# One place more between the parts of a page step in latent attention's head loop

### What is the reference?

```python
def attend_prompt(ql, qp, c, kpe):          # blocks of 128 queries, 8 heads
    s = (ql @ c + qp @ kpe) * SM_SCALE      # causal
    p = softmax(where(k_pos <= q_pos, s, -inf))
    return p @ c

def attend_paged(pt, ql, qp, cn, kn, ckv_pool, kpe_pool):   # one of 8 samples
    cp = ckv_pool[pt].reshape(-1, KV_LORA)  # 4096 rows
    kp = kpe_pool[pt].reshape(-1, QK_ROPE)
    s_past = (ql @ cp + qp @ kp) * SM_SCALE
    s_new = where(causal, (ql @ cn + qp @ kn) * SM_SCALE, -inf)
    p = softmax(concat([s_past, s_new]))
    return p[..., :n_past] @ cp + p[..., n_past:] @ cn
```

### What was edited?

The three parts of a page step stand two places apart in the head loop. Of step c = 4t+1, the scores are at place 1, the turn at place 3 and the value product at place 5 (before: 1, 2 and 4); the next two steps follow three places later each. The last value product of an even tile leaves the loop and is taken ahead of the next tile's first scores; in an odd tile it stays at place 9. Within a place TensorE now takes the parts of the page step right behind the head's scores, then the value product of head i-2, then the turn of head i-1; before, the order was scores, turn, value product, page step. ScalarE and VectorE take the lists at the same point of a place as before.

```diff
         def steps_before(t, what):
 
-            return [(what, step(4 * t))]
+            late = [("v", step(4 * t - 1))] if what == "s" and 4 * t % JB else []
+            return late + [(what, step(4 * t))]
 
         def steps_after(t, i):
 
             c, at = 4 * t + 1 + (i - 1) // 3, (i - 1) % 3
             if i < 1:
                 return []
-            if i == 9:
-                out = [("v", step(4 * t + 3))]
-                if (4 * t + 4) % JB == 0:
-                    out.append(("end", t // 2))
-                    if t == 1:
-                        out += [("s", STEPS), ("t", STEPS), ("v", STEPS)]
-                return out
             if at == 0:
-                return ([("v", step(c - 1))] if i > 1 else []) + [("s", step(c))]
-            return [("t", step(c))] if at == 1 else []
+                return [("s", step(c))]
+            if at == 1:
+                return [("v", step(c - 1))] if i > 2 else []
+            out = [("t", step(c))]
+            if i == 9 and (4 * t + 4) % JB == 0:
+                out += [("v", step(c)), ("end", t // 2)]
+                if t == 1:
+                    out += [("s", STEPS), ("t", STEPS), ("v", STEPS)]
+            return out
...
                             mmul(bank[:, 2 + i % 2, 0:n_k], qT[:, i, :], KT[:, i, 0:n_k], start=True, stop=True).then_inc(sc, 1)
+                        take(steps_after(t, i))
+                        if i >= 2:
+                            h, n = i - 2, H * t + i - 2
+                            pe.wait_ge(pt_kept, n + 1)
+                            for k in range(t + 1):
+                                mm = mmul(bank[:, 1, h * 64:(h + 1) * 64], probT[:, h % 2, k * P:(k + 1) * P], Vs[:, k, h * 64:(h + 1) * 64],
+                                          start=k == 0, stop=k == t)
+                            mm.then_inc(pv, 1)
                         if 1 <= i <= H:
...
                             mm.then_inc(pt, 1)
-                        if i >= 2:
-                            h, n = i - 2, H * t + i - 2
-                            pe.wait_ge(pt_kept, n + 1)
-                            for k in range(t + 1):
-                                mm = mmul(bank[:, 1, h * 64:(h + 1) * 64], probT[:, h % 2, k * P:(k + 1) * P], Vs[:, k, h * 64:(h + 1) * 64],
-                                          start=k == 0, stop=k == t)
-                            mm.then_inc(pv, 1)
-                        take(steps_after(t, i))
```

### What does the profiler show before the change?

The page is one execution under the profiler, slowest core; times in us unless marked ns, Lnnn a source line. Parts: engine busy times, 40 slices in busy tenths (PEclk is TensorE's granted clock), DMA queues, the critical chain, the costliest instruction groups (busy, mean ns, idle before and its releaser), DMA issues. The chain is left out here.

```text
span 4131.2 us, 48571 instructions
## 1 busy us (share of the span) xinstructions
PE 3708.4 (90%) x17208; PEld 2787.9 (67%) x17208; DVE 2485.7 (60%) x5442; ACT 991.0 (24%) x2784; POOL 1425.4 (35%) x1140
## 2 busy tenths in 40 slices
PE   9798967877999979989999889968999799899998
PEld 4487863545777767777777645547777677677776
DVE  0155543332698898874555523356988988855556
ACT  0123202222122255531101022212222555310100
POOL 0021111110043566565555100000336666555552
PEclk9899887888999989999999999989999899899999
DMA  3100038875487999999999675423889999999996
GB/s 137 45 13 21 26 113 248 252 245 157 175 344 287 371 402 416 416 403 380 391 400 390 258 257 197 159 82 144 316 304 357 400 416 416 407 395 393 390 395 256
DMA packets 363464, 1154.23 MB, mean 279 GB/s; under 512 B 30657, under 2 KB 154321, under 8 KB 335256
## 3 DMA queue, kind: packets, MB, share of 16 engines
q0 software_dynamic: 156848, 570.79, 35.6%
q1 hardware_dynamic: 180584, 511.13, 33.5%
q10 hardware_dynamic: 25792, 69.21, 4.4%
HBM read 1084.98 MB, written 61.52 MB: 278 GB/s over the span
## 5 line engine op out<-in xcount | busy, mean ns | idle before, releaser
L2141 POOL DMA_INDIRECT peer_ru<-in_u_rows,peer_expert x512 | 763.3, 1491 | 1535.8 <-DVE peer_dot L2459 753.7
L2225 PE MATMUL peer_bank<-peer_xT,peer_u 128*128 128x288 f32 x4096 | 1035.4, 410 | 0.0
L2225 PEld LDWEIGHTS peer_bank<-peer_xT,peer_u 128*128 128x128 f32 x4096 | 778.0, 193 | 207.2 <-issue 0.8
L2459 DVE CUSTOM_DVE_ANT_0 peer_ru<-peer_ru,x 128x1024 f32<-128x1024 f32 x512 | 626.4, 1224 | 451.3 <-PE peer_bank L2280 417.5
L2449 DVE SCALAR_TENSOR_TENSOR y<-peer_rv,peer_weight,y 128x1024 f32<-128x1024 f32 x512 | 658.7, 1287 | 91.7 <-issue 51.7
L2149 POOL DMA_INDIRECT peer_rv<-in_v_rows,peer_expert x512 | 530.9, 1037 | 231.6 <-issue 144.4
L2280 PE MATMUL peer_bank<-peer_u 128*128 128x288 f32 x1408 | 359.3, 418 | 38.3 <-DMA peer_u<-in_v 38.3
L2302 ACT ACTIVATE peer_act_g<-peer_dot 128x1 f32<-128x1 f32 x512 | 103.3, 202 | 1098.0 <-DVE peer_dot L2459 1090.3
L2280 PEld LDWEIGHTS peer_bank<-peer_u 128*128 128x128 f32 x1408 | 275.2, 196 | 120.3 <-DMA peer_u<-in_v 42.6
L2280 PE MATMUL peer_bank<-region 128*128 128x288 f32 x1408 | 345.0, 406 | 0.0
L2280 PEld LDWEIGHTS peer_bank<-region 128*128 128x128 f32 x1408 | 267.5, 190 | 73.9
(11 more groups left out here) (531 smaller groups left out, 4752.1 us busy)
## 6 DMA issues: line engine op xcount, KB each, us to landing
peer_u<-in_uT SPq DMA_DIRECT2D x128, 1024.0 KB, 8.7
peer_u<-in_v SPq DMA_DIRECT2D x32, 2048.0 KB, 12.3
region<-in_v SPq DMA_DIRECT2D x32, 2048.0 KB, 12.6
held<-in_w_in_o SPq DMA_DIRECT2D x30, 1792.0 KB, 7.3
held<-in_wq SPq DMA_DIRECT2D x16, 2048.0 KB, 9.1
mla_keys<-in_keysT SPq DMA_DIRECT2D x176, 144.0 KB, 4.9
scratch_early<-peer_hidden ACTq DMA_DIRECT2D x44, 576.0 KB
scratch_grids<-region ACTq DMA_DIRECT2D x24, 1056.0 KB, 9.4
```

Source lines behind the costliest of these rows:

```text
L2141: pool.indirect_dma_start(ru[:, n % U_ROWS, :], None, u_rows, bass.IndirectOffsetOnAxis(ap=expert[:, T, k:k + 1], axis=0)).then_inc(ru_in[ ...
L2225: mm = mmul(bank[:, UNIT_BANKS[i], 0:TD], u[:, h % URING, i % 2, k, :], xT[:, k, :], start=k == 0, stop=k == KD - 1)
L2459: V.tensor_tensor_reduce(r, r, x[:, T, :], 1.0, 0.0, ALU.mult, ALU.add, dot[:, n:n + 1]).then_inc(dot_ok, 1)
```

### How fast was the old version?

| | |
|---|---|
| median of 3 runs | 4132.95 us (4126.1 to 4141.3) |
| profiled execution, own time | 4132.94 us |
| profiled execution, span | 4131.2 us |
| TensorE matmuls busy | 3708.4 us (90%) |
| VectorE busy | 2485.7 us (60%) |
| ScalarE busy | 991.0 us (24%) |
| GpSimd busy | 1425.4 us (35%) |
| page scores, L1318, first matmul in the head loops | 660.96 us from the span's start |

### Did it help?

Run time went up by 0.56%.

The changed kernel took 4154.6 us (median of 14 runs, 4140.1 to 4176.45) and the kernel before 4129.94 us (median of 14 runs, 4121.88 to 4141.3). The ratio is 1.0056, 95% interval 1.0040 to 1.0071, so it is slower by about 24 us.

A forecast was written before the change was run, and what follows sets the result against it. It took TensorE in the head loops to be held in turn by ScalarE's exponentials and by page keys not landed. About -20 us and +12 us gave -8 us: 4125 us, 8 times in 10 between 4110 and 4139 us.

The forecast's parts named there:

- What the change was to save: In the head loops, some 20 us of TensorE's waits for ScalarE's exponentials, at most 27.5 us, was to go.
- The 8 us of gain: Whole kernel: about -20 us of waits for exponentials and +12 us of waits for keys, in sum -8 us.
- Keys take back part of it: A loop's second scores meet the same key landing with a longer wait: some 12 us more, from 12.0 us before.
- The step that failed: Page values in the head loops are asked for later but also needed later; keys may land sooner; no size given.
- The other side: Displaced value products purely add, late values stall TensorE each tile: four times 3.55 us, about 4147 us; over-0.5%-slower chance 0.04.
- a better clock: Value products leaving the loops may run at a tile's start in 1.93, not 3.55 us: under 2 us each, twice.

### Why was the prediction wrong?

The prediction was 4125 us, 8 times in 10 between 4110 and 4139 us, and 84% for no change. The change was slower: 4154.6 us against 4129.94 us, ratio 1.0056 (1.0040 to 1.0071).

**The main cause.** The change moves the value product of a page step behind the next step's scores. That product is what frees the ring of page values: six units, where each step reads four, so two gathers (indirect loads of page values, issued by GpSimd) of every step can be issued only after the value product of the step before. At the end of a head loop those gathers used to run while TensorE did the last scores. Now they start after these scores, and TensorE stands idle until they land: 7.78 us in tile 1, where it was 0.84 us. Waits for page values rose from 4.0 to 25.2 us. From the samples' first scores to the end of the last loop (the stretch) TensorE's idle time grew from 74.0 to 101.9 us. With the value products inside the loops alone put back ahead of the scores, the kernel took 4132.39 us, a ratio of 0.9999 (0.9981 to 1.0017), and waited for values no more. With the new places alone, and the old order of TensorE's work within a place, the ratio was 1.0075 (1.0050 to 1.0100), with 20.2 us of waits for values. With the new order within a place alone, and the old places, it was 1.0002 (0.9987 to 1.0018). So the late value products are shown to be the cause; how much of the 24 us comes by the late gathers, and how much by TensorE waiting for keys with the value product now behind the scores, is not shown.

**What the change was to save: right in the waits.** The prediction wanted some 20 us of waits for ScalarE's exponentials gone. They, with the new waits for its copies, fell from 34.9 to 16.9 us, by 18.0 us. The 8 us of gain that it expected in the end did not show even with the value products put back (0.9999, 0.9981 to 1.0017).

**Keys take back part of it: right, but mis-sized.** The prediction put 12 us more of waits for page keys on it: the second scores of a loop would meet the same landing with a longer wait, as the value product no longer stands ahead of them. In tile 1 these scores began 13.1 us after the first scores' end before and 13.4 us after, and their wait went from 2.12 to 7.88 us, as said. But it counted only that place; waits for keys rose by 26.6 us, from 17.0 to 43.6 us, as the third scores wait too (5.24 us in tile 1, where they did not wait before).

**The step that failed** is "Page values are asked for later, but are also needed later, so keys may land a little sooner". By it the later value products were to cost no wait for values. Both are later, but not by the same amount: the next to last value product of a loop went from place 7 to place 8, while the last one stays at place 9 in odd tiles and goes just ahead of the next tile's first scores in even ones. Of the 25.2 us of waits for values, 24.2 us stand at this last one. At the end of tile 1's loop 6.8 us lay between the end of one value product and the start of the next before, covered by the scores (2.8 us), turns and a head's products, and 9.1 us after, of which 7.78 us were a wait. The prediction's sum had no term for values. The measured one is 21.2 us, and with the terms of keys and exponentials it gives -18.0 + 26.6 + 21.2 = +29.8 us of waits, against 23.9 us more in the stretch; TensorE's matmuls took 4.0 us less there, and other waits fell by about 2 us.

**The other side was named.** The prediction's strongest way to a slower kernel was that the displaced value products are pure additions and that late values make TensorE wait at each tile, about 4147 us. The second half is what happened, at 4154.6 us; the first did not, as matmul time did not grow. The price was four times the 3.55 us of a value product, not the time of a gather, so that it came near is partly luck. Slower by more than 0.5% had been given 4%. The 4.0 us of waits for values in the kernel before were small only in the old order, in which the scores covered the gathers.

**The displaced value products gained nothing from a better clock.** The prediction held that they may run in 1.93 us instead of 3.55 us. The 3.55 us were read from a value product that stays in the loop; the two that leave it took 3.58 and 2.36 us in the kernel before. At the start of the next tile the trace shows 3.64 and 3.25 us, each right behind a wait for values of 4.83 and 6.70 us.

**What the rings have to do with it.** With 8 units of values instead of 6 the changed kernel's ratio fell to 1.0018 (1.0001 to 1.0035), while the same ring in the kernel before gave 1.0004 (0.9988 to 1.0019). The waits for values were gone, but waits for keys rose from 43.6 to 61.8 us, and TensorE's idle time in the stretch only fell from 101.9 to 96.7 us. With 7 units of keys instead of 6 the ratio fell to 1.0018 (1.0000 to 1.0035) as well, though waits for values stayed at 21.9 us, those for keys at 41.2 us, and the idle time at 100.3 us. Both runs also leave out two rows of a layer norm and their loads, and that alone was not tried in the changed kernel. So the rings' part in the 24 us stays open. Nor are more waits for keys a loss by themselves: with the value products put back they were 33.1 us, and with the new order alone 31.6 us, against 17.0 us before, and neither kernel was slower. The DMA engines were not full where the longest wait for values stands, with a share of 0.72 from tile 1's third scores to tile 2's first.

In the trace, the gather at 798.62 us is issued only once the value product of 795.32 us has ended, after 16.55 us of idle time on GpSimd. By this the trace agrees with the Trainium skill, "DMA: Bandwidth & Descriptors", section "Anatomy of one DMA — SWDGE (gpsimd) path", which says that DMA engines do not wait on semaphores and that the wait is on the issuing sequencer, ahead of dispatch. The Trainium skill, "DMA: Bandwidth & Descriptors", section "Rules for kernel authors", advises to issue a DMA early, compute, and wait for it late. The change delays both ends, the issue as well as the wait, and the trace shows the cost, 0.84 against 7.78 us of waiting.

### What carries over to other kernels?

Before a consumer is moved later in a software pipeline, ask what it frees. If its ring holds less than two steps, moving it moves the next load, and the slack between that load and its use shrinks if the use does not move as far. A wait that is near zero today says nothing of this; look at what work covers the load now, and whether it still will. Take waits in time order at the place of the change, not as totals. And when work moves from one span to another, compare the idle time of the spans, not their lengths.

### What did the runs show of the hardware that was not expected?

- GpSimd issued the four gathers of a step 1.24 us apart (776.08 to 777.32 us), and a gather landed 3.9 to 15.0 us after its issue, 7.9 us in the median, in the kernel before. The scores that cover it take 2.8 to 5.3 us. Where a wait for values ended a loop, 6.8 to 12.0 us lay between the end of one value product and the start of the next, in both kernels.
- A larger ring did not simply remove waits. With 8 units of values in the changed kernel the 25.2 us of waits for values were gone, and waits for keys rose by 18.2 us.
- One long wait for keys came and went from kernel to kernel. Tile 3's first scores waited 4.1 us in the kernel before and 4.2 us in the changed one, 15.8 and 19.4 us in these two with 8 units of values, but 14.5 us also with 6 units and the value products put back. Ahead of half of those keys the kernel loads 1536 KB of residual input, which took 12.8 us to land in the kernel before. What makes the wait long was not tried.
- With 7 units of keys in the changed kernel the second scores of tile 1's loop came 8.3 us after the first (16.1 us with 6 units), and the third 24.0 us after the second (20.1 us). The shortage moved to the next step.
